# The order of turns and copies inside an expert unit of a three-layer model

### Which function is being tuned?

```python
def expert_block(args):                      # layers 0 and 1: 32 experts, hidden 512, 2 per token
    xi, e = args
    return (jax.nn.silu(xi @ w1[e]) * (xi @ w3[e])) @ w2[e]
...
def swiglu(t, w_gu, w_dn):                   # layer 2: 64 experts, hidden 256, 8 per token
    g, u = jnp.split(t @ w_gu, 2, axis=-1)
    return (jax.nn.silu(g) * u) @ w_dn
...
def one_block(args):
    rb, e = args
    return swiglu(t_pad[rb], w_gu[e], w_dn[e]).astype(jnp.float32)
```

### What was edited?

TensorE makes all eight row turns of the next unit behind the first activation turn; nothing stands between the second activation turn and the second half of the down product any more except a register load. ScalarE makes both SiLUs first, then the copy of the first activation turn, the copy of the rows, and the copy of the second activation turn.

```diff
--- before.py
+++ after.py
@@ -2144,15 +2144,13 @@
 
         @block.tensor
         def _(pe):
-            def turn_x(u, half):
-                if half == 0:
-                    pe.wait_ge(s.x_moved, u + 1)
-                    pe.sem_inc(s.turning, 1)
-                for k in range(4 * half, 4 * half + 4):
+            def turn_x(u):
+                pe.wait_ge(s.x_moved, u + 1)
+                pe.sem_inc(s.turning, 1)
+                for k in range(KD):
                     last = nc.tensor.transpose(m.ps[:, 2, k * UR:(k + 1) * UR],
                                                xg[:, k * P:(k + 1) * P], m.ident[0:UR, 0:UR])
-                if half == 1:
-                    last.then_inc(s.x_turned, 1)
+                last.then_inc(s.x_turned, 1)
 
             def turn_a(u, half):
                 pe.wait_ge(acted[half], u + 2)
@@ -2196,12 +2194,11 @@
                 pe.wait_ge(acted[1], u + 1)
                 gate_and_up(gate, up, 1, 0, KD)
                 turn_a(u, 0)
-                turn_x(u + 1, 0)
+                turn_x(u + 1)
                 weights_there(2)
                 pe.wait_ge(s.y_copied, u + 1)
                 down_product(u, down, 0)
                 turn_a(u, 1)
-                turn_x(u + 1, 1)
                 after_hi = pe.value_load(r.start[0:1, bass.ds(e + 2, 1)], min_val=0, max_val=r.units)
                 down_product(u, down, 1)
                 return after_hi
@@ -2226,8 +2223,7 @@
                 for x in range(G):
                     expert_units((NS_ * i + k) * G + x, v, x, weights_there)
 
-            turn_x(0, 0)
-            turn_x(0, 1)
+            turn_x(0)
             with pe.Fori(0, rounds) as i:
                 for k in range(NS_):
                     group_units(i, k)
@@ -2266,10 +2262,10 @@
 
             def unit(u, b):
                 gate_silu(u, 0)
+                gate_silu(u, 1)
                 move_a(u, 0)
-                gate_silu(u, 1)
+                move_x(u + 1)
                 move_a(u, 1)
-                move_x(u + 1)
                 act.wait_ge(s.y_copied, u + 2)
                 act.sem_inc(s.sending, 1)
                 for h in range(2):
```

### What did one profiled run look like?

The page is one execution under the profiler, slowest core; times in us unless marked ns, Lnnn a source line. Parts: engine busy times, 40 slices in busy tenths (PEclk is TensorE's granted clock), DMA queues, the critical chain, the costliest instruction groups (busy, mean ns, idle before and its releaser), DMA issues. The chain is left out here.

```text
span 4018.1 us, 60234 instructions
## 1 busy us (share of the span) xinstructions
PE 3324.2 (83%) x21991; PEld 2014.0 (50%) x21992; DVE 1325.6 (33%) x2612; ACT 782.7 (19%) x1859; POOL 718.0 (18%) x773
## 2 busy tenths in 40 slices
PE   5989989996888868996998857966778889999995
PEld 3468659643544423344554423431445456776662
DVE  2576576524100122124110022037644431111114
ACT  1432343111111110011111111110133112222221
POOL 0015104201111110001111110033200033333334
PEclk7999999997999988997999978988778889999997
DMA  6321021245999982346999983320074369998985
GB/s 278 72 88 43 23 80 43 99 189 215 412 411 409 415 358 108 129 177 244 410 405 413 420 332 142 116 84 0 12 174 107 120 229 366 371 369 315 366 320 199
DMA packets 169626, 910.61 MB, mean 227 GB/s; under 512 B 68800, under 2 KB 71450, under 8 KB 123419
## 3 DMA queue, kind: packets, MB, share of 16 engines
q1 hardware_dynamic: 119324, 782.03, 50.6%
q10 hardware_dynamic: 28548, 76.60, 5.3%
q0 software_dynamic: 21632, 50.37, 3.7%
HBM read 847.35 MB, written 83.59 MB: 232 GB/s over the span
## 5 line engine op out<-in xcount | busy, mean ns | idle before, releaser
L2171 PE MATMUL ps<-moe_spare,moe_xT 128*64 128x128 f32 (+1 forms) x2944 | 521.0, 337 | 0.0
L2308 DVE TENSOR_TENSOR moe_act<-moe_sg,ps 64x128 f32<-64x128 f32 (+1 forms) x328 | 112.9, 344 | 951.0 <-ACT moe_sg L2256 951.0
L2169 PE MATMUL ps<-weight_ring,moe_xT 128*64 128x128 f32 (+1 forms) x2304 | 362.1, 318 | 46.0 <-DMA weight_ring<-in_w_dram 44.4
L2135 POOL COPY moe_xg<-moe_xin 64x1024 f32<-64x1024 f32 x172 | 176.9, 1028 | 1139.3 <-PE ps L2152 854.3
L2171 PEld LDWEIGHTS ps<-moe_spare,moe_xT 128*64 128x64 f32 x2944 | 372.4, 141 | 0.0
L2169 PE MATMUL ps<-moe_spare,moe_xT 128*64 128x128 f32 (+1 forms) x2208 | 341.0, 314 | 32.4 <-issue 32.4
L2171 PE MATMUL ps<-weight_ring,moe_xT 128*64 128x128 f32 (+1 forms) x2304 | 362.8, 318 | 0.0
L2169 PEld LDWEIGHTS ps<-weight_ring,moe_xT 128*64 128x64 f32 x2304 | 282.8, 142 | 153.4 <-issue 60.6
L2169 PEld LDWEIGHTS ps<-moe_spare,moe_xT 128*64 128x64 f32 x2208 | 267.1, 140 | 118.3 <-issue 77.9
L2171 PEld LDWEIGHTS ps<-weight_ring,moe_xT 128*64 128x64 f32 x2304 | 281.3, 142 | 0.0
L2256 ACT ACTIVATE moe_sg<-ps 64x128 f32<-64x128 f32 (+1 forms) x328 | 102.6, 313 | 784.7 <-PE ps L2171 767.0
(11 more groups left out here) (645 smaller groups left out, 5302.6 us busy)
## 6 DMA issues: line engine op xcount, KB each, us to landing
weight_ring<-in_w_dram SPq DMA_DIRECT2D x66, 2048.0 KB, 10.8
moe_spare<-in_w_dram SPq DMA_DIRECT2D x62, 2048.0 KB, 10.0
weight_ring<-in_w_exp_gu_dram SPq DMA_DIRECT2D x32, 2048.0 KB, 10.8
moe_spare<-in_w_exp_gu_dram SPq DMA_DIRECT2D x32, 2048.0 KB, 10.7
moe_y<-in_w_dram SPq DMA_DIRECT2D x22, 2048.0 KB, 10.6
modulation<-in_w_dram SPq DMA_DIRECT2D x22, 2048.0 KB, 10.8
expert_rows<-moe_y ACTq DMA_DIRECT2D x262, 128.0 KB
moe_spare<-in_w_exp_dn_dram SPq DMA_DIRECT2D x16, 2048.0 KB, 11.7
```

What stands on the lines that cost most here:

```text
L2135: nc.gpsimd.tensor_copy(xg[:], xin[:, b, :]).then_inc(s.x_moved, 1)
L2169: nc.tensor.matmul(m.ps[0:UR, half, 0:W], xT[:, k, :], gate[:, k, cols], start=(k == 0), stop=(k == KD - 1))
L2171: last = nc.tensor.matmul(m.ps[UR:P, half, 0:W], xT[:, k, :], up[:, k, cols], start=(k == 0), stop=(k == KD - 1))
L2308: nc.vector.tensor_tensor(act_[:, cols], sg[UR:P, cols], m.ps[UR:P, half, 0:W], ALU.mult).then_inc(acted[half], 1)
```

### How fast was the old version?

| | |
|---|---|
| median of 3 timed runs | 4047.27 us (4034.43 to 4047.91) |
| the profiled execution's span | 4018.1 us |
| TensorE busy (matmul) | 3324.2 us, 83% |
| VectorE busy | 1325.6 us, 33% |
| ScalarE busy | 782.7 us, 19% |
| GpSimd busy | 718.0 us, 18% |
| read from HBM | 847.35 MB |

### What was predicted before the run?

The weight stream was taken to bound layers 0 and 1, TensorE the last layer. The only term, +0.10 us a unit times 97, gave about +10 us; predicted 4054 us, range 4032 to 4072.

### Did it help?

Run time went up by 0.51%.

The changed kernel takes 4065.36 us (median of 6 runs, 4054.11 to 4078.19) against 4040.78 us for the kernel before (6 runs, 4027.1 to 4047.91). The ratio is 1.0051, 95% interval 1.003 to 1.0072: slower by 12 to 29 us.

A forecast was written before the change was run, and what follows sets the result against it.

The forecast's parts named there:

- a sum of +10 us: Last layer: +0.10 us a unit from the new order on ScalarE, times 97 units, about +10 us.
- only the 97 units of the last layer can move the end: Layers 0 and 1 run at the weight stream's rate, 414 GB/s; only in the last layer does TensorE set the time.
- moving row turns between them buys nothing unless they overrun: Both gaps of a last-layer unit end on ScalarE's copy; eight turns, issued in about 0.5 us, fit the first.
- +0.10 us a unit from the second SiLU ahead of the first copy: First gap, last layer: the first copy starts at about 3501.14 instead of 3501.04, behind the second SiLU.
- the second gap: Last layer, before the down product's second half: ends on ScalarE's copy, so it keeps its length, now empty.
- hidden nowhere since TensorE bounds: Last layer: the added 0.10 us a unit, about +10 us over 97 units, reaches the end in full.
- The rival for the other side: Earlier second activation and row copy close the idle 0.16 us a unit: about 15 us less, 4032 us; no separate chance.

### Why was the prediction right about the gaps and wrong about where the time went?

The forecast was 4054 us, within 4032 to 4072, from a sum of +10 us; measured were 4065.36 us and about +21 us by the ratio (0.0051 x 4041). The forecast's centre does not follow from its sum either: on the 4047.27 us then known +10 us gives 4057, not 4054. The range held the time and the direction was right, but the sum was half of what was measured, because its main term was missing; that the range held it all the same is luck.

**The main cause: the row turns release the gather, and the gather left the store's side.** GpSimd moves the rows of the unit after and starts the next gather as soon as TensorE has turned the eight row blocks. With all of them behind the first activation turn, in layer 0 the gather went out at 1310.44 us, 3.35 us ahead of the store of the unit's rows; before, it went out 0.78 us ahead. The weight stream, which bounds the experts of layers 0 and 1, fell from 412 to 404 GB/s, with the 16 DMA engines full in both, and the units of these layers took 974.3 instead of 957.7 us. With only the gather held back until the down product was done, and everything else as changed, the stream ran at 415 and 412 GB/s in the two layers and the kernel took 4044.27 us, 1.0009 (0.9989 to 1.0028) of before. With the gather held until the next unit's first SiLU, apart from the store on the other side, it ran at 406 and 407 GB/s and took 4057.66 us. The loss sits in the weight packets that start while the gather moves: 0.72 us each on average in layer 0 before, 0.80 after and 0.70 with the gather held back, against 0.62 us for all others in each of the three.

**Failed: "only the 97 units of the last layer can move the end", and so a price of nothing for layers 0 and 1.** It rested on a reading that is right as far as TensorE goes: layers 0 and 1 run at the rate of the stream. A run that lengthened TensorE's first gap there from 0.93 to 1.70 us in 67 units took 4065.54 us, the same as without. But what hides TensorE's losses is also what every other change to the transfers acts on directly. A layer at the DMA limit is closed to changes of TensorE's order and open to changes of when a transfer is issued. About 17 of the 21 us came from there (957.7 to 974.3 us in the units of these layers; 17 us by the ratios when the gather was held back).

**Failed: "moving row turns between them buys nothing unless they overrun".** For TensorE it all but holds: with the eight turns in the first gap and the SiLU order put back, the gap was 0.70 us against 0.68. But the step followed the turns to ScalarE's copies alone and not to the third engine that waits for them. That run, row turns moved and SiLUs in the old order, still took 4057.36 us, 1.003 (1.0013 to 1.0047).

**Right: +0.10 us a unit from the second SiLU ahead of the first copy.** The first gap, from the first activation turn to the down product, went from 0.68 to 0.78 us in the median of the last layer, in the kernel with that order alone too, and the copy that ends it starts 0.41 us after the turn instead of 0.31. In time it is small: the kernel with that order alone took 1.0011 (0.9994 to 1.0028) of before, 4 us where the sum has 10, so neither 10 us nor zero is excluded by the times. The trace has it as 10.2 us of first gaps in the last layer. That layer's units took 666.6 us before and 680.5 after, but also 675.9 with the row turns moved and the old SiLU order; one trace of each does not split the last layer's loss.

**Right: the second gap**, from the second activation turn to the second half of the down product, **keeps its length**, 0.59 us, with nothing in it.

**Nearly right: "hidden nowhere since TensorE bounds".** With two more SiLUs ahead of the copy in the last layer the sum of its first gaps grew by 42 us and the kernel took 43 us more (four runs, ratio 1.013 to 1.0195). What was hidden lies in two units whose gap ended on late weights: of 7.1 us of that wait 0.8 were left.

**The rival for the other side**, that the idle 0.16 us ahead of each first half would close, did not happen: the gap ends on the copy of the first activation turn, and that copy came 0.10 us later and not sooner.

In the Trainium skill, the page "DMA: Bandwidth & Descriptors" says in its section "Issuing engines are not separate DMA queues" that transfers issued by the scalar, sync and gpsimd engines run on the same 16 DMA engines and interleave. The trace agrees: the three queues' shares in layer 0 sum to 100.7% (93.6, 4.7 and 2.4), so a small gather stands in the way of the weights although another engine issues it.

What stays open is why weights lose less beside a gather that moves together with a store than beside one that moves alone. The runs show that they do, in eight traces without exception (956.6 to 962.6 us for the units of layers 0 and 1 in three kernels with the two together, 968.9 to 976.8 in five with them apart); none of them shows the mechanism. It is not just that a store packet is under way at that moment: in the kernel before, the weight packets that start beside the gather take 0.72 us with a store packet under way and without one. No run moved the store instead of the gather.

### What carries over to other kernels?

When an instruction moves, follow its semaphore to every engine that waits for it, and on to the transfers that this engine issues; the price may be paid in another stage than the one where the instruction waits. Where the DMA share is 1.0, compare GB/s and the packets' mean time and not the share: the engines can be just as full and move less. And a stage that hides lost compute does not hide a transfer issued at another time.

### What did the runs show that was not expected?

The weight stream's rate depends on what small transfers meet. In layers 0 and 1 gather and store are some 6% of the bytes (2.91 + 6.20 of 148.49 MB), but apart they cost the stream 2% more than together: 411 to 415 GB/s in three kernels with the two together, 402 to 407 in five with them apart. The lost time is in the weight packets themselves (0.563 to 0.575 us each, the queue's 4-byte packets included), and among these in the ones that start while the gather's packets move (0.72 to 0.80 us), not in the gather's own share (2.4 to 2.7%).
